# The convolution's sample taps of channel blocks 2 and 3 move from VectorE to TensorE

## The chip, the cores and the metric

One core of one Trainium2 chip runs the whole step. The metric is the device time of one execution in microseconds (us), median over several runs; less is better.

## The reference, cut to what matters

The kernel computes one inference step of a two-layer trunk for 256 prompt frames of one new stream and for 8 x 16 = 128 sample frames of eight running streams, 384 tokens in all. Each layer does this (1024 model channels; `conv_group` and `pool_group` each see 512 channels):

```
h = rms_norm(x, norm_g)
u = einsum('bld,de->ble', h, w_in)
a = u[..., :512] * sigmoid(u[..., 512:1024])
c, new_conv = conv_group(conv_hist, a, conv_w, conv_b, ln_g, ln_b)   # depthwise causal conv, 31 taps, layer norm, silu
z, new_pool = pool_group(pool_hist, u[..., 1024:], ...)              # means over 2, 4, 8, 16 frames, then a 128x128 product per group
x = x + einsum('ble,ed->bld', concat([c, z]), w_out)
x = x + swiglu(rms_norm(x))          # layer 0: dense; layer 1: two of eight experts
```

The depthwise convolution is y[t, ch] = sum over j of 0..30 of w[j, ch] * ext[t + j, ch], where ext is 30 history rows followed by the new rows. Prompt frames have a zero history; each of the eight sample streams has its own 30 history rows and 16 new ones. A layer norm over the 512 channels follows, so no channel of it can be finished before all of the convolution is.

## The kernel before, in words

**Layout.** Channels of the mixer lie on partitions. The 512 convolution channels are four blocks c = 0..3 of 128. `ext` holds for each block 30 zeros, 256 prompt columns, and eight segments of 46 columns (30 history, 16 new): `cext(c)` is the block, `c_sample(c, j, 16)` the eight runs of 16 columns that tap j reads, 46 columns apart. PSUM is `ps`, eight banks of 512 fp32 columns. The sums of block c lie in bank 2 + c: columns 0:256 for the prompt, 256:384 for the samples.

**Who does which taps.** For blocks 0 and 1, VectorE does prompt and sample taps alternately, one instruction per tap (`conv` of the vector program, lines 799 to 823; tap 0 is a multiply at L815, the others a multiply and add into PSUM at L818). For blocks 2 and 3 (`PE_CONV = [2, 3]`), TensorE does the prompt taps: a depthwise tap is a matmul whose stationary operand is a diagonal 128x128 matrix of the tap's weights, which ScalarE writes to `diag` (L636). They are fp32 matmuls (L1254). The sample taps of blocks 2 and 3 are on VectorE, in the call `conv(l, [(2, True), (3, True)], 0, TAPS)` at L945; their sums lie apart from the prompt's, in columns 384:512 of banks 2 and 3.

**Order by hand.** Each engine's program is written out and runs in order; semaphores join them. After the w_in product of a layer, TensorE's order is: `conv(0, 0, TAPS)` (prompt taps of block 2), four groups of state transposes (L1206), `conv(1, 0, 20)` (block 3), eight matmuls for the pooling group (L1268, L1270), `conv(1, 20, TAPS)`, then the mean of the layer norm (four fp32 matmuls with a matrix of 1/512 over the four `y_sb(c)`, L1288), the first w_out slice (`w_out(0, tb)`, 36 matmuls, recorded at L284 to L286), and the mean of squares (L1297). TensorE's wait before the mean is on `z_lo` (the pooled result's low part, VectorE L949), and then on `y_ready` block by block.

VectorE's order is: block 0, block 1, sample taps of blocks 2 and 3, four `z_lo` instructions (L949), then it waits for `mean_done` and subtracts the mean (L956), then three `make_lo` of w_out tiles (L264).

ScalarE's order is: copies of the transposed states to `stage_c` (L675), four `z_hi` (L680), then it waits for `conv_done` (all three calls of the vector `conv`) and for `pe_conv_done`, and copies the four blocks with their bias to `y_sb` (L689, L690, L693). Blocks 2 and 3 take two copies each there, since their prompt and sample sums lie in different banks. After the mean come the squares (L697) and the square root (L701).

GpSimd does the pooling windows and gives `z_in`; SyncE issues the loads and state stores.

Every product of `w_hi`, `w_lo` with `a_hi`, `a_lo` is three fp32r matmuls (`product`, L284 to L286). After the mixer the feed-forward part follows; both layers use the same code up to that point.

Of the kernel before, what the change touches and what calls it, by code (L numbers as in the profile page):

```python
# [22 lines left out]
ACT = mybir.ActivationFunctionType  # L23
AXX = mybir.AxisListType.X

P = 128
D = 1024
KD = D // P
SEQ = 256
NSEQ, DSEQ = 8, 16  # L30
TOK = SEQ + NSEQ * DSEQ
NTB = TOK // P
CH = 512
NCB = CH // P
TAPS = 31
# [32 lines left out]
PE_CONV = [2, 3]  # L68
# [21 lines left out]
def build(nc, a):  # L90
    ctx = ExitStack()
    with ctx:
# [11 lines left out]
        def sem(name):  # L104
# [33 lines left out]
        diag = [place("diag2", 32 * P, offset=at["w_hi"] + 2 * TILE * 4),  # L138
                place("diag3", 32 * P, offset=at["w_lo"] + 2 * TILE * 4)]
# [33 lines left out]
        ps = ctx.enter_context(nc.psum_tensor("ps", [P, 8, 512], F32))  # L173

        def cext(c):
            return ext[:, c * CEXT:(c + 1) * CEXT]
# [5 lines left out]
        def c_sample(c, off, n):  # L182
            return cext(c)[:, CHIST + SEQ:].rearrange("p (s t) -> p s t", t=CSEG)[:, :, off:off + n]
# [4 lines left out]
        def streams(ap):  # L188
            return ap.rearrange("p (s t) -> p s t", t=DSEQ)

        def y_sb(c):
            return ext[:, c * WIN:(c + 1) * WIN]
# [10 lines left out]
        def state_cols(i, c):  # L203
# [8 lines left out]
        S = {n: sem(n) for n in (  # L212

            "x_loaded0 x_loaded1 x_loaded2 const_loaded prm_loaded_sp prm_loaded_act prm_loaded_pool "
            "prm_turned prm_ready mean_w_ready mhalf_ready "

            "ssq_done ms_ready rstd_ready gbc_loaded h_ready ht_done hT_hi hT_lo "

            "blk_done sig_done gated p_done "

# [364 lines left out]
        def _(act):  # L585
# [4 lines left out]
            for l in range(LAYERS):  # L590
# [89 lines left out]
                    act.activation(a_hi[:, (4 + g) * TOK:(5 + g) * TOK], ps[:, Z_BANK[g], 0:TOK], ACT.Copy,  # L680
                                   scale=prm[:, C_PS + 4 * l + g:C_PS + 4 * l + g + 1]).then_inc(S["z_hi"], 1)

                act.wait_ge(S["conv_done"], 3 * (l + 1))
                for c in range(NCB):
                    if c in PE_CONV:
                        act.wait_ge(S["pe_conv_done"], 2 * l + PE_CONV.index(c) + 1)
                    bias = prm[:, C_CB + 4 * l + c:C_CB + 4 * l + c + 1]
                    if c in PE_CONV:
                        act.activation(y_sb(c)[:, 0:SEQ], ps[:, 2 + c, 0:SEQ], ACT.Identity, bias=bias)  # L689
                        act.activation(y_sb(c)[:, SEQ:TOK], ps[:, c, TOK:TOK + P], ACT.Identity, bias=bias)\  # L690
                           .then_inc(S["y_ready"], 1)
                    else:
                        act.activation(y_sb(c), ps[:, 2 + c, 0:TOK], ACT.Identity, bias=bias)\  # L693
                           .then_inc(S["y_ready"], 1)
                for c in range(NCB):
                    act.wait_ge(S["xc_done"], 4 * l + c + 1)
                    act.activation(y_sq(c), y_sb(c), ACT.Square).then_inc(S["sq_done"], 1)  # L697
# [4 lines left out]
                for c in range(NCB):  # L702
                    act.wait_ge(S["xn_done"], 4 * l + c + 1)
                    act.activation(y_sb(c), y_sb(c), ACT.Silu, scale=prm[:, C_LG + 4 * l + c:C_LG + 4 * l + c + 1],
                                   bias=prm[:, C_LB + 4 * l + c:C_LB + 4 * l + c + 1]).then_inc(S["c_done"], 1)
# [22 lines left out]
            for tb in range(NTB):  # L728
                act.activation(gate[:, tb * NE:(tb + 1) * NE], lg[:, tb * NE:(tb + 1) * NE], ACT.Exp,
                               bias=rmax[:, NTB + tb:NTB + tb + 1]).then_inc(S["exp_done"], 1)  # L730
# [30 lines left out]
        def _(dve):  # L761
# [37 lines left out]
            def conv(l, jobs, first, end):  # L799

                if first == 0:
                    dve.wait_ge(S["gated"], 4 * l + max(c for c, _ in jobs) + 1)
                    dve.wait_ge(S["hist_ready"], 2 * NCB * (l + 1))
                for j in range(first, end):
                    for c, sample in jobs:
                        if not sample:
                            o, src = ps[:, 2 + c, 0:SEQ], cext(c)[:, j:j + SEQ]
                        else:

                            o = streams(ps[:, c, TOK:TOK + P] if c in PE_CONV else ps[:, 2 + c, SEQ:TOK])  # L810
                            src = c_sample(c, j, DSEQ)
                        col = C_CW + (l * TAPS + j) * NCB + c
                        w = prm[:, col:col + 1]
                        if j == 0:
                            ins = dve.tensor_scalar(o, src, w, None, ALU.mult)  # L815
                        else:
                            dve.wait_ge(S["conv_step"], steps[0] - len(jobs) + 1)
                            ins = dve.scalar_tensor_tensor(out=o, in0=src, scalar=w, in1=o, op0=ALU.mult, op1=ALU.add)  # L818
                        ins.then_inc(S["conv_step"], 1)
                        steps[0] += 1  # L820
                if end == TAPS:
                    dve.wait_ge(S["conv_step"], steps[0])
                    dve.sem_inc(S["conv_done"], 1)
# [81 lines left out]
            for l in range(LAYERS):  # L905
# [36 lines left out]
                conv(l, [(1, False), (1, True)], 0, 7)  # L942
                gated(l, 3)
                conv(l, [(1, False), (1, True)], 7, TAPS)
                conv(l, [(2, True), (3, True)], 0, TAPS)  # L945
                for g in range(NCB):
                    dve.wait_ge(S["z_hi"], 4 * l + g + 1)
                    o = (4 + g) * TOK
# [58 lines left out]
            for tb in range(NTB):  # L1007
                cols = slice(tb * NE, (tb + 1) * NE)
                ins = dve.tensor_tensor(lg[:, cols], ps[:, 4, cols], rb[:, :], ALU.add)
# [5 lines left out]
            for tb in range(NTB):  # L1015
# [3 lines left out]
                ins = dve.tensor_tensor(m4(cmp_eq)[:, tb], other, own, ALU.is_equal)  # L1019
            link(ins)  # L1020
            for tb in range(NTB):
                ins = dve.tensor_tensor(cmp_eq[:, tb * NE * NE:(tb + 1) * NE * NE],
                                        cmp_eq[:, tb * NE * NE:(tb + 1) * NE * NE], low[:, :], ALU.mult)
# [11 lines left out]
            for b in range(3):  # L1035
                ins = dve.tensor_scalar(posb[:, b * NTB * NE:(b + 1) * NTB * NE], post[:, :], 1.0, float(P * b),
                                        ALU.subtract, ALU.subtract)
# [10 lines left out]
            for tb in range(NTB):  # L1048
                ins = dve.tensor_scalar(gate[:, tb * NE:(tb + 1) * NE], gate[:, tb * NE:(tb + 1) * NE],
                                        rsum[:, NTB + tb:NTB + tb + 1], None, ALU.mult)  # L1050
# [31 lines left out]
        def _(pe):  # L1082
# [106 lines left out]
            for l in range(LAYERS):  # L1189
                pe_hT(2 * l, range(NTB))  # L1190
                if l == 0:
# [5 lines left out]
                    for i in range(LAYERS):  # L1197
                        n = TAPS * NCB
                        ins = pe.transpose(ps[:, 6, C_CW + i * n:C_CW + (i + 1) * n],
                                           prm_rows[0:n, (1 + i) * P:(2 + i) * P], ident[0:n, 0:n])  # L1200
# [8 lines left out]
                for j in range(12):  # L1209
# [10 lines left out]
                    for k in range(KD):  # L1220
                        o = s * TILE + k * 256 + m * P
# [27 lines left out]
                def conv(i, first, end):  # L1249
                    c = PE_CONV[i]  # L1250
                    pe.wait_ge(S["gated"], 4 * l + c + 1)
                    for j in range(first, end):
                        pe.wait_ge(S["diag_ready"], (2 * l + i) * TAPS + j + 1)
                        ins = pe.matmul(ps[:, 2 + c, 0:SEQ], diag[i][:, j * P:(j + 1) * P], cext(c)[:, j:j + SEQ],  # L1254
                                        start=j == 0, stop=j == TAPS - 1)
                    if end == TAPS:
                        ins.then_inc(S["pe_conv_done"], 1)
                conv(0, 0, TAPS)
                pe.wait_ge(S["gated"], 4 * (l + 1))
                for n in range(NPST, NST):  # L1260
                    states(n)
# [3 lines left out]
                for g in range(NCB):  # L1265
# [4 lines left out]
                    pe.matmul(streams(ps[:, Z_BANK[g], SEQ:TOK]), pool_w[:, g * P:(g + 1) * P],  # L1270
                              p_sample(g, PHIST, DSEQ), start=True, stop=True).then_inc(S["z_done"], 1)
                conv(1, 20, TAPS)

                def w_out(s, tb):
                    for i in range(2):
# [10 lines left out]
                for c in range(NCB):  # L1286
                    pe.wait_ge(S["y_ready"], 4 * l + c + 1)
                    ins = pe.matmul(ps[:, 6, 0:TOK], mean_w[:, :], y_sb(c), start=c == 0, stop=c == NCB - 1)  # L1288
# [218 lines left out]
```

## Time and profile before

| | us |
|---|---|
| median of 3 timed runs | 1452.8 |
| lowest and highest | 1452.46, 1453.05 |
| span of the profiled execution | 1453.4 |
| TensorE busy in it | 1380.2 |
| VectorE busy in it | 1041.2 |
| ScalarE busy in it | 792.8 |

The profiled execution has no time on record apart from its span, which is 0.6 us above the median of the timed runs; its durations can be set against the median as they stand. A matmul's recorded duration includes its run through the array, and the next one starts before it ends; so the pace of a series of matmuls is read from the starts, not from the durations. An fp32 matmul stands as two records (two passes); a transpose stands as one. In a timeline, a row is the start and the length of a merged series, and the bracket is the idle time ahead of it and what ended it.

### The profile page before, as it was taken

The numbers are of one execution on the slowest core, as the hardware profiler recorded it, in microseconds if no ns is written. First come the engines' busy times: TensorE is split into PE (matmuls) and PEld (weight loads), VectorE is DVE, ScalarE is ACT, GpSimd is POOL, SyncE is SP. The second block draws the span as 40 slices with busy tenths as digits, with TensorE's granted clock in tenths as the row PEclk, the third lists the DMA queues.
The fourth block names the chain that finished last, engine by engine and source line by source line (L and its number), as shares of the span: only waits on it lengthen the run. The fifth ranks groups of instructions, "written<-read, shape, count | busy, mean of one in ns | idle before, by whom it ended". The sixth has DMA issues, their size and how long they took to land.

```text
span 1453.4 us, 17788 instructions
## 1 busy us (share of the span) xinstructions
PE 1380.2 (95%) x6492; PEld 1152.1 (79%) x6493; DVE 1041.2 (72%) x1196; ACT 792.8 (55%) x892; POOL 69.2 (5%) x120
## 2 busy tenths in 40 slices
PE   5999899999998989689999999999999999999994
PEld 5986788888887977578888888888888888888883
DVE  4795633333327795568799798898887997997984
ACT  5554322232215553367677677665776766766752
POOL 1050100000000231000000000000000000000000
PEclk9999999999998999799999999999999999999997
DMA  9114433433143114379999999999999999999971
GB/s 314 67 53 159 159 116 119 141 117 117 51 150 98 47 52 124 111 261 366 332 344 358 326 348 363 312 342 367 328 347 321 348 353 324 354 355 323 346 261 70
DMA packets 252825, 343.13 MB, mean 236 GB/s; under 512 B 6252, under 2 KB 222724, under 8 KB 252758
## 3 DMA queue, kind: packets, MB, share of 16 engines
q1 hardware_dynamic: 249542, 335.78, 68.6%
q0 software_dynamic: 1424, 4.31, 1.0%
q10 hardware_dynamic: 1792, 2.18, 0.4%
q8 instruction: 39, 0.64, 0.2%
q14 instruction: 28, 0.23, 0.0%
HBM read 339.01 MB, written 3.23 MB: 235 GB/s over the span
## 4 chain that ended last, share of the span: by engine, by line
PE 85%; DVE 10%; ACT 2%; issue 1%; DMA 1%; POOL 0%; SPq 0%; DVEq 0%; POOLq 0%; ACTq 0%
PE ps L284 26%; PE ps L286 25%; PE ps L285 25%; DVE ps L818 5%; PE ps L1173 3%; PE ps L1120 2%; DVE w_lo L264 1%; DMA raw<-in_w_in 1%; PE ps L1184 1%; PE ps L1186 1%; PE ps L1288 1%; DVE ext L778 1%; ACT ext L504 1%; DVE x L900 1%; DVE a_lo L785 1%
## 5 line engine op out<-in xcount | busy, mean ns | idle before, releaser
L264 DVE TENSOR_TENSOR w_lo<-raw,w_hi 128x2048 fp32r<-128x2048 f32 x317 | 717.2, 2288 | 126.9 <-ACT w_hi L260 126.7
L260 ACT ACTIVATE w_hi<-raw 128x2048 fp32r<-128x2048 f32 x317 | 596.3, 1916 | 4.9 <-DMA raw<-in_w_in 4.1
L284 PE MATMUL ps<-w_hi,a_hi 128*128 128x512 f32 x1064 | 419.8, 395 | 8.2 <-DVE ft_lo L838 5.5
L286 PE MATMUL ps<-w_hi,a_lo 128*128 128x512 f32 x1064 | 415.7, 391 | 0.0
L285 PE MATMUL ps<-w_lo,a_hi 128*128 128x512 f32 x1064 | 415.7, 391 | 0.0
L543 ACT ACTIVATE ft_hi<-ps 128x256 fp32r<-128x256 f32 x121 | 46.5, 385 | 390.5 <-PE ps L1120 390.5
L284 PEld LDWEIGHTS ps<-w_hi,a_hi 128*128 128x128 f32 x1064 | 200.6, 189 | 54.3 <-issue 8.4
L286 PEld LDWEIGHTS ps<-w_hi,a_lo 128*128 128x128 f32 x1064 | 200.5, 188 | 42.0
L285 PEld LDWEIGHTS ps<-w_lo,a_hi 128*128 128x128 f32 x1064 | 200.7, 189 | 41.3 <-issue 0.6
L284 PE MATMUL ps<-w_hi,ft_hi 128*128 128x512 f32 x484 | 200.9, 415 | 0.0
L286 PE MATMUL ps<-w_hi,ft_lo 128*128 128x512 f32 x484 | 191.5, 396 | 0.0
L285 PE MATMUL ps<-w_lo,ft_hi 128*128 128x512 f32 x484 | 191.1, 395 | 0.0
L838 DVE TENSOR_TENSOR ft_lo<-ps,ft_hi 128x256 fp32r<-128x256 f32 x121 | 51.0, 421 | 146.7 <-ACT ft_hi L543 146.7
L818 DVE SCALAR_TENSOR_TENSOR ps<-ext,prm,ps 128x256 f32<-128x256 f32 (+1 forms) x360 | 109.9, 397 | 0.0
L286 PEld LDWEIGHTS ps<-w_hi,ft_lo 128*128 128x128 f32 x484 | 91.3, 189 | 20.7
L285 PEld LDWEIGHTS ps<-w_lo,ft_hi 128*128 128x128 f32 x484 | 91.9, 190 | 16.4
L284 PEld LDWEIGHTS ps<-w_hi,ft_hi 128*128 128x128 f32 x484 | 92.1, 190 | 16.0
L284 PE MATMUL ps<-a_hi,w_hi 128*128 128x384 f32 x192 | 66.3, 345 | 6.6 <-DVE a_lo L785 6.6
L1377 POOL TENSOR_TENSOR stat<-stat,mhalf 128x1 f32<-128x1 f32 x15 | 12.2, 817 | 1187.0 <-DVE stat L771 1187.0
L285 PE MATMUL ps<-a_lo,w_hi 128*128 128x384 f32 x192 | 65.4, 341 | 0.0
L286 PE MATMUL ps<-a_hi,w_lo 128*128 128x384 f32 x192 | 65.3, 340 | 0.0
L832 DVE TENSOR_TENSOR act_b<-ps,silu 128x256 f32<-128x256 f32 x121 | 50.5, 417 | 8.8 <-ACT silu L536 8.8
(151 smaller groups left out, 957.7 us busy)
## 6 DMA issues: line engine op xcount, KB each, us to landing
raw<-in_moe_w_gate SPq DMA_DIRECT2D x88, 1024.0 KB, 7.5
raw<-in_moe_w_up SPq DMA_DIRECT2D x88, 1024.0 KB, 8.3
raw<-in_moe_w_down SPq DMA_DIRECT2D x88, 1024.0 KB, 7.5
raw<-in_w_in SPq DMA_DIRECT2D x12, 1024.0 KB, 12.0
raw<-in_dense_w_gate SPq DMA_DIRECT2D x11, 1024.0 KB, 5.4
raw<-in_dense_w_up SPq DMA_DIRECT2D x11, 1024.0 KB, 5.4
raw<-in_dense_w_down SPq DMA_DIRECT2D x11, 1024.0 KB, 5.0
raw<-in_w_out SPq DMA_DIRECT2D x8, 1024.0 KB, 5.1
```

Of the source, the lines that this page charges most:

```text
L260: act.activation(slot(w_hi, s), slot(raw, s), ACT.Copy).then_inc(hi_ready[s], 1)
L264: dve.tensor_tensor(slot(w_lo, s), slot(raw, s), slot(w_hi, s).bitcast(F32), ALU.subtract)\
L284: pe.matmul(out, lh, rh, start=start, stop=False)
L285: pe.matmul(out, lh, rl, start=False, stop=False)
L286: return pe.matmul(out, ll, rh, start=False, stop=stop)
L504: act.activation(ext[:, tb * D:(tb + 1) * D], x[:, tb * D:(tb + 1) * D], ACT.Square, accum_out=stat[:, tb:tb + 1]).then_inc(S["ssq_done"], 1)
L543: act.activation(ft_hi[:, b * FT:(b + 1) * FT], ps[:, f.bank(l), 0:FT], ACT.Copy)\
L818: ins = dve.scalar_tensor_tensor(out=o, in0=src, scalar=w, in1=o, op0=ALU.mult, op1=ALU.add)
L832: dve.tensor_tensor(act_b[:, :], ps[:, f.bank(l), FT:2 * FT], silu[:, :], ALU.mult)\
L838: dve.tensor_tensor(ft_lo[:, b * FT:(b + 1) * FT], ps[:, f.bank(l), 0:FT], ft_hi[:, b * FT:(b + 1) * FT].bitcast(F32), ALU.subtract)\
L1120: ins = pe.transpose(ps[:, f.bank(l), i * P:(i + 1) * P], act_b[:, i * P:(i + 1) * P], ident[:, :])
L1173: ins = pe.matmul(ps[:, 2 + i, (k % 4) * P:(k % 4 + 1) * P], h[:, tb * D + k * P:tb * D + (k + 1) * P], onehot[:, tb * P:(tb + 1) * P], st ...
```

## The change

The 31 sample taps of block 2 and of block 3 leave VectorE. TensorE does them as matmuls with the same diagonal matrices, 128 columns each, after the prompt taps of the same block, into columns 256:384 of the same bank. The wait on `hist_ready` goes with them. `conv_done` is now waited for at two per layer, and each of blocks 2 and 3 is copied to `y_sb` by one 384-column instruction instead of two.

```
ScalarE
-                act.wait_ge(S["conv_done"], 3 * (l + 1))
+                act.wait_ge(S["conv_done"], 2 * (l + 1))
                 for c in range(NCB):
                     if c in PE_CONV:
                         act.wait_ge(S["pe_conv_done"], 2 * l + PE_CONV.index(c) + 1)
                     bias = prm[:, C_CB + 4 * l + c:C_CB + 4 * l + c + 1]
-                    if c in PE_CONV:
-                        act.activation(y_sb(c)[:, 0:SEQ], ps[:, 2 + c, 0:SEQ], ACT.Identity, bias=bias)
-                        act.activation(y_sb(c)[:, SEQ:TOK], ps[:, c, TOK:TOK + P], ACT.Identity, bias=bias)\
-                           .then_inc(S["y_ready"], 1)
-                    else:
-                        act.activation(y_sb(c), ps[:, 2 + c, 0:TOK], ACT.Identity, bias=bias)\
-                           .then_inc(S["y_ready"], 1)
+                    act.activation(y_sb(c), ps[:, 2 + c, 0:TOK], ACT.Identity, bias=bias).then_inc(S["y_ready"], 1)
VectorE
-                            o = streams(ps[:, c, TOK:TOK + P] if c in PE_CONV else ps[:, 2 + c, SEQ:TOK])
+                            o = streams(ps[:, 2 + c, SEQ:TOK])
...
-                conv(l, [(2, True), (3, True)], 0, TAPS)
TensorE
                     for j in range(first, end):
                         pe.wait_ge(S["diag_ready"], (2 * l + i) * TAPS + j + 1)
-                        ins = pe.matmul(ps[:, 2 + c, 0:SEQ], diag[i][:, j * P:(j + 1) * P], cext(c)[:, j:j + SEQ],
-                                        start=j == 0, stop=j == TAPS - 1)
-                    if end == TAPS:
-                        ins.then_inc(S["pe_conv_done"], 1)
+                        pe.matmul(ps[:, 2 + c, 0:SEQ], diag[i][:, j * P:(j + 1) * P], cext(c)[:, j:j + SEQ],
+                                  start=j == 0, stop=j == TAPS - 1)
+
+                def conv_samples(i):
+
+                    c = PE_CONV[i]
+                    pe.wait_ge(S["hist_ready"], 2 * NCB * (l + 1))
+                    for j in range(TAPS):
+                        ins = pe.matmul(streams(ps[:, 2 + c, SEQ:TOK]), diag[i][:, j * P:(j + 1) * P],
+                                        c_sample(c, j, DSEQ), start=j == 0, stop=j == TAPS - 1)
+                    ins.then_inc(S["pe_conv_done"], 1)
                 conv(0, 0, TAPS)
+                conv_samples(0)
...
                 conv(1, 20, TAPS)
+                conv_samples(1)
```

## Rows read from the trace of the kernel before

**Rows 1.** The chain that ended last, layer 0: start, length (us), what.
```profile
94.89 0.61 DVE ps L815 x2
95.50 15.51 DVE ps L818 x60
...
111.16 0.63 DVE a_lo L949
...
111.87 5.46 PE ps L1288 x8
117.33 0.43 PE ps L284
...
118.11 0.23 PE ps L286
...
125.83 2.59 PE ps L1297 x8
```

**Rows 2.** Timeline of TensorE, layer 0, from the convolution to the mean.
```profile
76.80 13.55 PE L1254 MATMUL ps<-ext,diag 128*128 128x256 f32 x62
90.18 1.91 PE L1206 MATMUL ps<-ident,ext 128*122 128x128 f32 x16
91.93 8.80 PE L1254 MATMUL ps<-ext,diag 128*128 128x256 f32 x40
100.57 0.59 PE L1268 MATMUL ps<-ext,pool_w 128*128 128x256 f32 x2
101.00 0.38 PE L1270 MATMUL ps<-ext,pool_w 128*128 128x128 f32 x2
101.22 0.60 PE L1268 MATMUL ps<-ext,pool_w 128*128 128x256 f32 x2
...
103.19 4.91 PE L1254 MATMUL ps<-ext,diag 128*128 128x256 f32 x22
111.87 5.46 PE L1288 MATMUL ps<-ext,mean_w 128*128 128x384 f32 x8 [3.77 <-DVE a_lo L949]
```

**Rows 3.** Windows of layer 0: stretch, length, busy time of each engine, granted clock, DMA.
```profile
108.00:112.00 4.00, 0.23 (x2) 0.16 (x1) 3.84 (x14) 0.91 (x2) 0.00 (x0) 0.88 0.00 0
112.00:117.40 5.40, 5.40 (x9) 2.95 (x10) 1.38 (x4) 1.38 (x5) 0.00 (x0) 0.50 0.00 0
```

**Rows 4.** The gather of layer 1 (L1173), its place in the chain: fp32, 128 columns.
```profile
702.93 5.36 PE ps L1173 x48
```

**Rows 5.** L1173 in windows: TensorE's matmul and weight-load busy time, granted clock, DMA.
```profile
702.70:708.20 5.50, 5.43 (x48) 5.36 (x48) 1.00 1.09 353
610.10:614.00 3.90, 3.86 (x18) 3.90 (x19) 0.50 0.00 0
614.00:618.70 4.70, 4.63 (x32) 4.44 (x31) 0.76 0.89 280
```

**Rows 6.** Line L1173 from 702 to 712 us: ns least, median, most.
```profile
L1173 PEld LDWEIGHTS ps<-ext x48: 187/192/193, 702.5 to 707.9; 128*128 128x128 f32 x48
```

**Rows 7.** Timeline of ScalarE, layer 0.
```profile
94.95 1.08 ACT L675 ACTIVATE stage_c<-ps 122x512 f32<-122x512 f32 x2 [4.82 <-POOL ext L1445]
98.12 0.59 ACT L675 ACTIVATE stage_c<-ps 76x512 f32<-76x512 f32 x1 [2.08 <-DMA out_new_conv_sample<-stage_c]
99.69 0.59 ACT L675 ACTIVATE stage_c<-ps 30x512 f32<-30x512 f32 x1 [0.97 <-DMA out_new_conv_sample<-stage_c]
101.42 2.55 ACT L680 ACTIVATE a_hi<-ps,prm 128x384 fp32r<-128x384 f32 x4 [1.15 <-PE ps L1270]
111.09 1.05 ACT L693 ACTIVATE ext<-ps,prm 128x384 f32<-128x384 f32 x2 [7.12 <-DVEq L823]
```

**Rows 8.** Timeline of VectorE, layer 1, the same place.
```profile
525.39 15.59 DVE L818 SCALAR_TENSOR_TENSOR ps<-ext,prm,ps 128x128 f32<-128x128 f32 x60
...
547.35 1.95 DVE L956 TENSOR_TENSOR ext<-ext,ps 128x384 f32<-128x384 f32 x4 [4.02 <-PE ps L1288]
```

**Rows 9.** Timeline of TensorE, layer 1, the mean.
```profile
541.86 5.46 PE L1288 MATMUL ps<-ext,mean_w 128*128 128x384 f32 x8 [3.77 <-DVE a_lo L949]
```

## The prediction

> **What bounds the kernel now.** I read the table of engines first: TensorE is busy for 1380.2 of 1453.4 us, so nearly everywhere a microsecond of TensorE is a microsecond of the kernel. The exceptions are the stretches where it waits, and the question is whether the changed taps lie in one. The chain of the first layer [rows 1] says yes: the last thing ahead of the layer norm's mean is VectorE's 62 sample taps of blocks 2 and 3, 94.89 to 111.01, then one `z_lo` (L949), then the mean on TensorE at 111.87. From there on the chain is TensorE's: the mean to 117.33, the first w_out slice to 125.83, the mean of squares for 2.59 us. So the 16 us that leave VectorE are on the path. The reader should not take them as the gain: what counts is how late TensorE is without them.
>
> The timeline of TensorE [rows 2] answers that. It works without a gap from 76.80 on and is idle for only 3.77 us before the mean. Its last series ahead of the gap starts at 103.19 with 22 records. The pace of these taps is the distance from the first series to the next: (90.18 - 76.80) / 62 = 0.216 us per record, so a following instruction could start at 103.19 + 22 x 0.216 = 107.94.
>
> The gap has a second cost. The granted clock falls from 0.88 to 0.50, 1.2 GHz, in the windows around the mean [rows 3], after TensorE has sat idle. The mean takes 5.46 us where the mean of squares, the same eight records of 384 columns, takes 2.59 us; and w_out's 36 matmuls take 125.83 - 117.33 = 8.50 us where the steady pace, (125.83 - 118.11) / 34 = 0.227, would make 8.18 [rows 1]. Idle time and slow clock together are what TensorE could win in a layer: 3.93 (107.94 to 111.87) + 2.87 + 0.32 = 7.12 us.
>
> **What the change removes.** VectorE loses two L815 and 60 L818 per layer, 94.89 to 111.01. Nothing takes their place there: VectorE waits for `z_hi`, then for the mean, and its three `make_lo` stay behind the mean. ScalarE loses two 128-column copies per layer; they were hidden or will be.
>
> **What it adds.** TensorE gets 2 x 31 fp32 products of 128 columns per layer, with a stationary load for each record. The trace has no such tap, but has three near rows. The gather of layer 1 is the nearest: fp32, full 128x128 stationary operand changed each time, 128 columns, accumulating, 48 records in 5.36 us of chain at clock 1.00 [rows 4, 5]: 0.112 per record, 0.223 per product, 6.92 us for 31. The pooling group's sample product reads eight runs of 16 columns out of longer segments, as the new taps do: 101.00 to 101.22, 0.22 per product [rows 2], 6.82 us for 31. The lower bound is half the pace of the 256-column taps, 0.108 per record, 6.69 us. I take 6.87, between the two rows of the right width. The clock will hold: in the gather's first run it stood at 0.50 and rose to a mean of 0.76 in the next window while nothing but such records ran [rows 5], so a dense series of them does not let it fall.
>
> The Trainium skill ("TensorE: Matmul & The Clock Gate", Part 3, The mechanism) says that a weight load overlaps matmuls in flight only when it goes to other row groups, which would expose each load here. By this trace it does not hold for this form: 48 loads of 192 ns, 9.2 us, lie within the gather's 5.36 us [rows 4, 6]. What it would make of the time is the second rival.
>
> **The sum.** The moved work comes in two portions of 6.87 us. The first, behind block 2, delays the state transposes, the pooling products and block 3. The transposes start at 97.05 instead of 90.18, the first group is done 0.44 later, and ScalarE's stage copies begin at 97.5 instead of 94.95 and, by the same spacing, end at 102.8 [rows 7]; the first pooling product needs its bank at 100.57 + 6.87 = 107.44, so they stay hidden by over 4 us (the state stores with them). The pooling products end at 110.06, `z_hi` by about 110.8, `z_lo` begins to be ready at once after that; blocks 0 to 2 are copied to `y_sb` by 112.4. None of this is late, for TensorE itself goes on to 107.94 + 2 x 6.87 = 121.68 before it may take the mean.
>
> Block 3's copy then starts, about 0.55 us (half of 1.05 for two [rows 7]) to 122.3; the mean of blocks 0 to 2 takes three quarters of 2.59, to 123.6, so the copy is hidden by over 1 us. Without that cover it would cost its 0.6. TensorE was not idle, so the mean runs at full clock: end at 121.68 + 2.59 = 124.27, against 117.33 before, 6.94 later. w_out starts at full pace and gives back 0.32. Net: 6.62 us later per layer (2 x 6.87 added, 7.12 absorbed). Squares, root, reciprocal and the rest hang on the mean and shift with it: `xc` and the `make_lo` of w_out tiles are queued behind the mean on VectorE, the weight loads behind those on SyncE, each with its old distance.
>
> Layer 1 has the same shape to a hundredth: 60 taps of 15.59 us, the same 3.77 gap, the same 5.46 mean, VectorE waiting 4.02 for it [rows 8, 9]. So the sum is 2 x 6.62 = 13.2. Set against the profiled execution, 1453.4 becomes 1466.6; that span is 0.6 above the median, and against the median it is 1452.8 + 13.2 = 1466.0. Bounds: at 6.69 per portion 0.7 less, 1465.3; at 6.92 it is 0.2 more, 1466.2.
>
> **The rivals.** *The short runs slow the tap.* A new tap reads eight runs of 16 columns at offsets that change with j, one series of 62 where the trace shows single products. If each run lost a quarter of its time, a portion would take 8.6 us, 3.4 more per layer and 6.9 in all: 1472.9; the slowest pace of such a record in the trace, 18 in 3.90 us at half clock [rows 5], would bring 1466.0 + 4 x 6.6 = 1492. Against it: the pooling product, with the same runs, shows none of it. The Trainium skill ("SBUF — State Buffer", Door 1) says that accesses which cross to a new 16-byte line pay; a run of 16 words can touch five lines instead of four, which by the page speaks for this rival, though no row here shows it.
>
> *The loads are exposed.* A load of 0.192 us ahead of each of the 62 records of a portion is 11.9 us, 47.6 for the four portions: 1513.6. The gather speaks against it, as said.
>
> *The mean stays slow.* If something, block 3's copy above all, opens a gap so that the clock is still or again at 0.50, the mean costs 2.87 more and w_out 0.32: 1466.0 + 6.4 = 1472.4. TensorE has no idle time planned, so I give it little.
>
> *Not slower: the taps cost one record each.* The transposes of the same width are one record per 128 columns: 16 in 1.75 us, 0.109 each [rows 2]. If a tap took that, a portion would be 3.39, the two 6.78, and 7.12 is absorbed: 0.3 less per layer, 1452.1, no measurable change. The turning point is a tap of 7.12 / 62 = 0.115 us; under it the removal of VectorE's wait would win. Against it: every fp32 product in the trace that isn't a transpose has two records.
>
> **How the numbers follow.** Forecast 0.87, short runs 0.05, exposed loads 0.02, slow mean 0.02, one record 0.02, and 0.02 for a gain from a source that I don't see. 0.2% is 2.9 us, about what a measurement of this kernel can tell. All cases but the last two are slower by more: slower 0.96; within, 0.02; faster, 0.02. The time is the forecast's, 1466.0. The range starts a microsecond below its lower bound (small waits at engine hand-overs that I took from single rows) and reaches half way to the short-run and slow-mean cases, 1464.2 to 1469.5; what lies outside is under 2 in 10.
>
> **What would show it.** Right: TensorE without a gap from 76.8 to the mean, which starts near 121.7 in layer 0, with clock 1.00 and 2.6 us long; each series of 62 new records 6.9 us long; VectorE idle from about 94.7 until `z_hi`, and idle again until the mean ends near 124.3; TensorE about 14 us busier in each layer than before. Wrong: new records at over 0.13 us each or under 0.10; a gap ahead of the mean; a bracket on the pooling products that names ScalarE's copies or the stores. The prediction fails as a whole if anything between the mean of one layer and the w_in of the next has slack that absorbs a shift: I assume none, since all of it hangs on the mean.

## The result, and the profile after

The changed kernel takes 1470.2 us (median of four, 1469.7 to 1470.4), the kernel before 1452.6 in the same comparison: ratio 1.0123, 95% interval 1.0109 to 1.0138, 17.6 us slower. The forecast was slower, 1466.0, with a range to 1469.5; the sign and the mechanism were right and the size was short by 4.

TensorE's timeline in layer 0, the same stretch as [rows 2]:

```profile
78.11 13.55 PE L1247 MATMUL ps<-ext,diag 128*128 128x256 f32 x62
91.49 7.22 PE L1255 MATMUL ps<-ext,diag 128*128 128x128 f32 x62
98.55 1.91 PE L1199 MATMUL ps<-ident,ext 128*122 128x128 f32 x16
100.30 8.80 PE L1247 MATMUL ps<-ext,diag 128*128 128x256 f32 x40
...
111.56 4.91 PE L1247 MATMUL ps<-ext,diag 128*128 128x256 f32 x22
116.31 7.21 PE L1255 MATMUL ps<-ext,diag 128*128 128x128 f32 x62
123.36 2.75 PE L1290 MATMUL ps<-ext,mean_w 128*128 128x384 f32 x8
```

The two rows at L1255 are new. From the start of one series to the next are 98.55 - 91.49 = 7.06 and 123.36 - 116.31 = 7.05 us, and there is no bracket ahead of the mean: TensorE never idles, and the mean takes 2.75 us instead of 5.46. VectorE's timeline in the same layer:

```profile
110.41 2.58 DVE L942 SCALAR_TENSOR_TENSOR a_lo<-ps,prm,a_hi 128x384 fp32r<-128x384 f32 x4 [14.44 <-ACT a_hi L680]
126.14 1.95 DVE L949 TENSOR_TENSOR ext<-ext,ps 128x384 f32<-128x384 f32 x4 [13.15 <-PE ps L1290]
...
137.54 2.55 DVE L954 RECIPROCAL sgm<-sgm 128x384 f32<-128x384 f32 x1 [2.85 <-ACT sgm L695]
```

VectorE's 16 us of taps have become 14.44 us of waiting for the pooled products, and another 13.15 us of waiting for the mean. ScalarE's timeline shows what was called cover in the prediction:

```profile
99.27 1.09 ACT L675 ACTIVATE stage_c<-ps 122x512 f32<-122x512 f32 x2 [7.80 <-PE ps L1199]
102.44 0.59 ACT L675 ACTIVATE stage_c<-ps 76x512 f32<-76x512 f32 x1 [2.08 <-DMA out_new_conv_sample<-stage_c]
103.79 0.59 ACT L675 ACTIVATE stage_c<-ps 30x512 f32<-30x512 f32 x1 [0.76 <-DMA out_new_conv_sample<-stage_c]
109.79 2.55 ACT L680 ACTIVATE a_hi<-ps,prm 128x384 fp32r<-128x384 f32 x4 [5.42 <-PE ps L1271]
112.24 1.52 ACT L688 ACTIVATE ext<-ps,prm 128x384 f32<-128x384 f32 x3
123.56 0.58 ACT L688 ACTIVATE ext<-ps,prm 128x384 f32<-128x384 f32 x1 [9.81 <-PE ps L1255]
```

The stage copies end at 104.4, over 4 us ahead of the first pooling product (108.94), and the last block's copy runs beside the mean of the other three. Both were hidden.

A useful measure is the stretch from the first prompt tap on TensorE to the reciprocal (L961 before, L954 after): both ends hang on nothing outside. Before, it is 129.06 - 76.80 = 52.26 us and, in layer 1, 52.31; after, 59.43 and 59.44. That is 14.3 us for both layers where 13.2 were forecast. The spans differ by 14.9 (1453.4 and 1468.3), the medians by 17.6. So about 1 us is an error in the terms of the sum, and some 3 us lie between the one execution that the sum was read from and the median.

### The profile page after: what moved, and what is told of

Its sections match the earlier page's. It is cut to its first block, busy times and chain, and to the rows that moved or that the text cites. A ratio compares the mean times of both kernels' runs of the same rounds, so it can differ in the third digit from the quotient of the medians.

```text
span 1468.3 us, 18152 instructions
## 1 busy us (share of the span) xinstructions
PE 1402.2 (95%) x6740; PEld 1176.8 (80%) x6741; DVE 1009.5 (69%) x1072; ACT 793.0 (54%) x888; POOL 69.3 (5%) x120
## 3 DMA queue, kind: packets, MB, share of 16 engines
q10 hardware_dynamic: 1792, 2.18, 0.4%
## 4 chain that ended last, share of the span: by engine, by line
PE 91%; DVE 4%; ACT 2%; issue 1%; DMA 1%; POOL 0%; SPq 0%; DVEq 0%; POOLq 0%; ACTq 0%
PE ps L284 26%; PE ps L286 25%; PE ps L285 25%; PE ps L1247 4%; PE ps L1166 3%; PE ps L1255 2%; PE ps L1113 2%; DVE w_lo L264 1%; DMA raw<-in_w_in 1%; PE ps L1177 1%; PE ps L1179 1%; DVE ext L772 1%; ACT ext L504 1%; DVE x L894 1%; DVE a_lo L779 1%
## 5 line engine op out<-in xcount | busy, mean ns | idle before, releaser
L812 DVE SCALAR_TENSOR_TENSOR ps<-ext,prm,ps 128x256 f32<-128x256 f32 x240 | 78.7, 417 | 0.0
```

## The experiments

Fifteen runs follow: ten edited kernels, the changed kernel once more, and four more of the kernel before. They fall into four groups, each timed beside the kernel before on the same chip; its median was 1451.9, 1451.7, 1452.1 and 1452.2. "Convolution to mean's end" is the time from the first prompt tap on TensorE to VectorE's subtraction of the mean; it is 40.57 us in the first trace of the kernel before and 48.03 in that of the changed one.

**Both kernels once more, and three further traces of the kernel before.** No edit.

> The kernel before, unchanged, once more. The measured change is +17.6 us by the medians but +14.9 by the two profiled spans, and the shift between convolution start and mean is 7.4 to 7.5 us in each layer of the traces. Theory A (the sum was right but for the size of two terms, and the profiled execution of before was a long one): the timed executions of the kernel before have spans near 1450.8, about 2.6 under the profiled 1453.4, and a second trace has its convolution stages unchanged (mean 5.5 us at clock 0.50, gap 3.8 us) but other stretches shorter. Theory B (the profile's own overhead differs between kernels): spans of timed executions are 1453.4 again.

> The changed kernel once more, to see how far stretches vary that have nothing to do with the change (start to w_in 76.80 against 78.11, dense part 0.63 longer, last expert 1.6 shorter in the pair of traces). Theory A: 1470, span 1468.3, 62 sample records in 7.06 us in both layers again, mean 2.75 us. Theory B (an own slow-down of the changed kernel outside the convolution): the same stretches differ from the kernel before in the same direction again.

> A third trace of the kernel before. Theory A (the cost of the idle gap ahead of the mean differs from execution to execution with the moment at which the clock falls): the stretch from convolution to mean's end lies between 38.0 and 40.6 us in each layer with the granted clock of the mean between 0.5 and 1.0, and everything else outside the places where TensorE idles is the same to 0.1 us. Theory B: the stretch is 40.57 in both layers again.

> A fourth trace of the kernel before, hoping for one of its short executions (its timed spans reach from 1448.7 to 1453.6). Theory A: a span S has a sum of the two stretches from convolution to mean's end and of the first dense unit that accounts for most of 1453.4 - S. Rival: the difference lies in one stall elsewhere.

> A fifth trace of the kernel before, for the same: with a span under 1449.5, both means should run at a granted clock near 1.00 and end near 38 us after the convolution's start.

The mean of each layer in the timelines of TensorE. The second trace ("again" in the table):

```profile
112.07 4.34 PE L1288 MATMUL ps<-ext,mean_w 128*128 128x384 f32 x8 [3.76 <-DVE a_lo L949]
539.09 5.46 PE L1288 MATMUL ps<-ext,mean_w 128*128 128x384 f32 x8 [3.76 <-DVE a_lo L949]
```

The fourth trace, the one with the shortest span:

```profile
112.21 4.49 PE L1288 MATMUL ps<-ext,mean_w 128*128 128x384 f32 x8 [3.76 <-DVE a_lo L949]
539.43 4.21 PE L1288 MATMUL ps<-ext,mean_w 128*128 128x384 f32 x8 [3.76 <-DVE a_lo L949]
```

| trace of the kernel before | span | mean, layers 0 and 1 | conv. to reciprocal, both layers | later part of dense stage |
|---|---|---|---|---|
| first (predicted from) | 1453.4 | 5.46, 5.46 | 104.6 | 294.0 |
| again | 1451.0 | 4.34, 5.46 | 103.2 | 292.5 |
| third | 1453.3 | 5.46, 5.46 | 104.6 | 294.1 |
| fourth | 1449.0 | 4.49, 4.21 | 101.7 | 292.4 |
| fifth | 1450.5 | 4.26, 5.46 | 103.1 | 292.4 |

(The last column runs from VectorE's first addition into x after layer 0's mixer to the first one ahead of layer 1.) The gap is 3.76 or 3.77 us each time; what differs is how long the mean is slow after it. Windows of the fourth trace of the kernel before (stretch, length, busy time of the five engines, granted clock, DMA):

```profile
108.00:112.00 4.00, 0.46 (x3) 0.05 (x1) 3.84 (x14) 0.57 (x2) 0.00 (x0) 1.00 0.00 0
112.00:114.00 2.00, 1.79 (x3) 1.17 (x4) 1.69 (x4) 1.73 (x6) 0.00 (x0) 0.54 0.00 0
114.00:116.00 2.00, 2.00 (x5) 1.00 (x4) 0.00 (x0) 0.00 (x0) 0.00 (x0) 0.60 0.00 0
116.00:118.00 2.00, 2.00 (x10) 1.47 (x9) 1.26 (x3) 0.67 (x2) 0.00 (x0) 1.00 0.00 0
```

Here the clock fell to the 1.2 GHz level only as the gap ended and was back at 2.4 GHz within 4 us; in [rows 3] it stayed at 0.50 through all of 112.0 to 117.4.

The main point of theory A of the first repeat held: the timed executions of the kernel before span 1448.7 to 1453.6, and each is 1.8 us shorter than its own time, so the profiled span of 1453.4 belongs to an execution of 1455.2 us, near the top of that kernel's times (1450.3 to 1456.1 in all its runs). One detail did not hold: in the repeat the mean was not 5.5 us in both layers.

The third trace came out as its theory B said, 40.57 us from convolution to mean's end in both layers, as in the first. The fourth has the other outcome and bears out its theory A: of the 4.4 us between its span and the first's, 2.9 lie in the two stretches and 1.6 in the dense stage, with no stall elsewhere; what is left nearly cancels. At the start of that stage the granted clock is 0.50 from 173 to 175 us in the first and third trace and 1.00 in the other three. The expectation for the fifth trace, that in a span under 1449.5 both means run near full clock, does not hold: in the fourth trace, at 1449.0, they took 4.49 and 4.21. Set against the changed kernel's two stretches, 118.9 us, the fourth trace is 17.2 us shorter and the first 14.3.

The Trainium skill ("TensorE: Matmul & The Clock Gate", Part 1) says that the number of matmuls that run slow at a kernel's start varies from run to run of the same kernel. Behind a gap in the middle of a kernel the traces show the like, 4.21 to 5.46 us for the same eight records.

The repeat of the changed kernel has a median of 1469.4, span 1467.3 and the same 48.04 us in both layers. Its four timed runs lie within 0.8 us of one another, where the kernel before spreads over 4.3 to 5.8 us in each group. Those are few runs; versions further down that have no gap either but stall elsewhere spread over 4 to 6 us. Start to convolution is 77.5 and 78.1 in the two traces of the changed kernel, 76.7 to 77.2 in the five of the kernel before.

**Leave the taps out.** Output incomplete, as said; the edit on VectorE:

```
-                conv(l, [(2, True), (3, True)], 0, TAPS)
```

> Leaves out the sample taps of blocks 2 and 3 altogether, so its output isn't the reference's. Theory A: TensorE runs from 76.8 to the mean without a gap, the mean starts near 107.9 and takes 2.75 us at clock 1.00; per layer 3.93 + 2.75 + 0.3 = 7.0 us less than the kernel before, 14.0 in all: 1438.6. It is the bound on what any placement of these taps can win. Rival (another wait takes the place of the one removed: pooled results, ScalarE's copies): the mean starts later than 108.5 and the gain is under 12.

Measured 1440.9, 0.9925 of before (0.9911 to 0.9938). TensorE's timeline:

```profile
77.84 13.55 PE L1253 MATMUL ps<-ext,diag 128*128 128x256 f32 x62
...
104.23 4.91 PE L1253 MATMUL ps<-ext,diag 128*128 128x256 f32 x22
108.98 2.74 PE L1287 MATMUL ps<-ext,mean_w 128*128 128x384 f32 x8
```

The mean starts 31.14 us after the convolution (31.14 was read from the kernel before as 107.94 - 76.80) and VectorE begins to subtract it at 33.93. The stage is what was said. The gain is 11.0 where 14.0 was expected, and that is the same 3 us again: the expectation took the gap and the slow clock of the first trace as the price in the median. Nothing else took the wait's place. In this trace the stretch from convolution to reciprocal is 45.33 us in both layers. The kernel before is 6.9 us longer per layer in its first trace, 6.4 in the mean of the five and 5.4 at the least: that is what there is to absorb.

**Half of the change.** Block 2's samples on TensorE, block 3's on VectorE:

```
-                conv(l, [(2, True), (3, True)], 0, TAPS)
+                conv(l, [(3, True)], 0, TAPS)
...
                 conv(0, 0, TAPS)
+                conv_samples(0, TAPS).then_inc(S["pe_conv_done"], 1)
```

> Half of the change: the sample taps of block 2 on TensorE, those of block 3 stay on VectorE. TensorE bounds: from the kernel without these taps, 33.93 us from the convolution's start to the mean's end, plus 62 x 0.114 = 7.06 gives 40.99 per layer, and 1440.9 + 14.1 = 1455.0 in all, half way between the kernel without the taps and the changed one; 3 above the kernel before. Rival (the gain of the overlap is there already with half): below 1451.9. VectorE should end early, idle of some 6 us before z_lo.

Measured 1455.5, ratio 1.0027 (1.0016 to 1.0037). Convolution to mean's end is 40.99 and 40.98, as expected to the last digit. With 0, 31 and 62 taps per layer on TensorE the medians are 1440.9, 1455.5 and 1469.4: 14.6 and 13.9 us a step, where 2 x 7.06 is 14.1. TensorE's time alone sets all three; VectorE is idle ahead of `z_lo` in the last two, for 2.11 us with half of the change (some 6 were expected) and 14.44 with all of it.

**Fill the gap with useless work.** The kernel before with, in each layer:

```
                 conv(1, 20, TAPS)
+                for j in range(16):
+                    ins = pe.matmul(ps[:, 5, SEQ:TOK], diag[1][:, j * P:(j + 1) * P], cext(3)[:, j:j + P],
+                                    start=True, stop=True)
+                ins.then_inc(S["pe_conv_done"], 1)
```

> The kernel before with 16 fp32 matmuls of 128 columns more on TensorE in the idle gap ahead of the mean of each layer; their sums go to unused PSUM columns. Theory A (idle time there lets the clock fall, and the slow mean and the slow start of w_out are the price): the mean runs at clock 1.00 and takes 2.75 us, 3.0 us per layer less, 6 in all: 1446.6. Rival (the slow mean is a matter of its operands, not of the idle time): no change, 1452.6, mean still 5.5.

TensorE's timeline, and further down the same engine among the experts:

```profile
109.32 3.73 PE L1274 MATMUL ps<-ext,diag 128*128 128x128 f32 x32
113.26 2.82 PE L1292 MATMUL ps<-ext,mean_w 128*128 128x384 f32 x8 [0.20 <-DVE a_lo L949]
...
1019.59 0.49 PE L284 MATMUL ps<-w_hi,a_hi 128*128 128x512 f32 x1 [2.43 <-issue]
```

In the mixer the theory is right: without idle time the mean takes 2.82 us on the same operands, the granted clock is 1.00, the stretch to mean's end is 37.93 and 37.92, 2.6 us under the first trace of before. The time is not: 1453.8, ratio 1.0013 (1.0004 to 1.0022), slower where 6 us less was expected. The trace shows where it went. The two stretches to the reciprocal are 98.6 us, 4.8 under the mean of the kernel before. Lost are 1.3 us ahead of the convolution, 1.5 between the two stretches (the clock is slow at the start of the dense stage, as in the first trace of before) and 1.4 behind them. In the last part lies the last row: among the experts TensorE stands for 2.43 us and waits for nothing that the chain or the bracket names. No trace of the kernels with none, 31 or 62 taps on TensorE has that row.

**A longer gap.** The kernel before, four taps of both sample blocks done twice:

```
+                conv(l, [(2, True), (3, True)], 0, 4)
+                dve.wait_ge(S["conv_step"], steps[0])
                 conv(l, [(2, True), (3, True)], 0, TAPS)
```

> The kernel before, with the first four taps of both sample blocks done twice on VectorE, so that TensorE idles about 2.3 us longer ahead of each mean (gap 6.1 instead of 3.8 us). Theory A (in the kernel before the clock falls in only part of the executions, or late, and the spread of its times from 1450.3 to 1456 is mostly that): with the longer gap it falls always, so the mean takes 5.5 us in both layers, the timed runs lie within 2 us of one another, and the median is 1455.2 (the slow executions of the kernel before) plus 2 x 2.3 = 1459.8, 8 above the kernel before. Rival (the spread comes from elsewhere): median 1451.8 + 4.6 = 1456.4 and a spread of 5 us as before.

```profile
114.03 4.72 PE L1290 MATMUL ps<-ext,mean_w 128*128 128x384 f32 x8 [5.95 <-DVE a_lo L951]
543.80 4.87 PE L1290 MATMUL ps<-ext,mean_w 128*128 128x384 f32 x8 [5.95 <-DVE a_lo L951]
```

Measured 1456.6, 4.5 more than before, spread 2.7 us. The theory's number (1459.8) and its mean of 5.5 us are wrong and the rival's median (1456.4) is right: the added time is the added gap, 2 x 2.18, and no more. The spread is nearer the theory's 2 us than the rival's 5. In layer 0 the granted clock was 0.88 in 108 to 112 us, 0.50 to 116, 0.53 to 118 and 1.00 after that: much of the slow stretch lay in the longer gap itself, where it costs nothing, and it ended 3.8 us after the mean's start. That the median of before is below its first trace because the clock "falls in only part of the executions" is not so; it falls in every one of the five, and what varies is when and for how long.

**Contiguous reads.** The changed kernel with 128 columns in one run for each sample tap (the sample outputs are others):

```
-                                        c_sample(c, j, DSEQ), start=j == 0, stop=j == TAPS - 1)
+                                        streams(cext(c)[:, j:j + P]), start=j == 0, stop=j == TAPS - 1)
```

> The changed kernel, but each sample tap reads 128 columns in one run instead of eight runs of 16, so the sample outputs aren't the reference's. Theory A (0.114 us per record is the pace of any dense series of fp32 records of 128 columns with a new stationary operand, runs or not): 62 records in 7.06 us again, time 1469.4 as the changed kernel. Rival (the short runs cost the 2% over the gather's 0.112, or more): a series in 6.9 or less, 0.6 us less in all, or up to 1.5.

```profile
90.12 7.08 PE L1255 MATMUL ps<-ext,diag 128*128 128x128 f32 x62
97.04 1.91 PE L1199 MATMUL ps<-ident,ext 128*122 128x128 f32 x16
```

A series now takes 97.04 - 90.12 = 6.92 us, 0.1116 per record, the gather's pace of [rows 4]; with the eight runs it was 7.06, 0.1139. The rival is right: the short runs cost 2%, 0.56 us in all four series. The medians, 1468.8 and 1469.4, differ by as much, but they are from two chips and that alone would not be clear of noise. The direction is that of the rule of the Trainium skill cited in the prediction ("SBUF — State Buffer", Door 1); the size is under a tenth of the 6.9 us that I had priced.

**Only some taps on TensorE.** Ten or fourteen taps of block 2 go to TensorE; VectorE adds the rest into the same columns of bank 4, after TensorE has left it:

```
-                conv(l, [(2, True), (3, True)], 0, TAPS)
+                conv(l, [(3, True)], 0, NSPLIT)
+                dve.wait_ge(S["pe_conv_done"], 2 * l + 1)
+                conv(l, [(2, True), (3, True)], NSPLIT, TAPS)
...
                 conv(0, 0, TAPS)
+                conv_samples(0, NSPLIT).then_inc(S["pe_conv_done"], 1)
```

> Only taps 0 to 9 of block 2's samples go to TensorE, the other 21 and all of block 3 stay on VectorE, which adds to the sums in the same bank; the output is the reference's. Theory A: TensorE has 20 records more, 33.93 + 2.28 = 36.2 us from the convolution to the mean's end, VectorE is ready at about the same time, the clock stays at 1.00: 2.3 per layer over the kernel without the taps, 1445.5, 6.4 under the kernel before. Rival (as with the 16 filler matmuls, where the trace showed the mean 2.6 us earlier per layer and the timed runs no gain): 1450 to 1454, with the loss in stretches outside the mixer.

> As the version with ten taps of block 2 on TensorE, but fourteen. TensorE bounds: 33.93 + 28 x 0.114 = 37.1 us from convolution to mean's end, clock 1.00; 1440.9 + 2 x 3.2 = 1447.3 without a stall elsewhere. With ten taps the trace has a 3.1 us stall of TensorE near 1017 us that ends with nothing awaited. Theory A (that stall depends on where the code lies, not on the mixer): it may be absent here, and then the median is 1447 to 1448. Rival (any kernel with some TensorE taps and VectorE taps has it): 1450 to 1452.

With ten, TensorE's timeline, in the mixer and among the experts:

```profile
110.75 2.82 PE L1300 MATMUL ps<-ext,mean_w 128*128 128x384 f32 x8
...
1017.34 0.79 PE L285 MATMUL ps<-w_hi,a_hi 128*128 128x512 f32 x1 [3.11 <-issue]
```

Convolution to mean's end is 36.55 with ten and 37.13 with fourteen (36.2 and 37.1 expected). The medians are 1449.4, ratio 0.9983 (0.9973 to 0.9994), and 1449.9, ratio 0.9987 (0.9977 to 0.9996): both faster than the kernel before, by under 0.2%, and 3.9 and 2.6 us over the expectation. The eleven times with ten taps fall in groups, the lowest five from 1447.3 to 1448.5 and the highest four from 1452.1 to 1453.1. The stall is in the trace again, 3.11 us with ten taps and 3.33 with fourteen.

What the stall costs is seen on VectorE, in the distance between two of its additions into x at the same places of the expert loop. First the kernel before, then the version with ten taps:

```profile
1009.04 1.41 DVE L893 SCALAR_TENSOR_TENSOR x<-ps,gate,x 128x512 f32<-128x512 f32 x2
1057.84 1.41 DVE L893 SCALAR_TENSOR_TENSOR x<-ps,gate,x 128x512 f32<-128x512 f32 x2
...
1002.19 1.41 DVE L894 SCALAR_TENSOR_TENSOR x<-ps,gate,x 128x512 f32<-128x512 f32 x2
1057.14 1.41 DVE L894 SCALAR_TENSOR_TENSOR x<-ps,gate,x 128x512 f32<-128x512 f32 x2
```

The distance is 48.80 us before and 54.95 with ten taps. The mixer won what was planned: its two stretches to the reciprocal are 95.9 us, 7.5 under the mean of the kernel before. The loop then lost 6.15 of it in the traced execution, which is one of the long ones.

**Shift the code.** The version with ten taps, and 24, 64 or 112 moves more to a register in TensorE's program ahead of its wait for the router's mask:

```
+            pad = pe.alloc_register("pad")
+            for i in range(24):
+                pe.reg_mov(pad, i)
             pe.wait_ge(S["mask_ready"], 1)
```

> The version with ten taps of block 2 on TensorE, with 24 register moves more in TensorE's program while it waits for the router's mask. Theory A (the stall of TensorE near 1017 us in the three kernels with 20 to 32 more matmul records comes from where the code of the expert part lies): with the code shifted the stall is absent in at least one of the three shifts, and there the median is 1445.5 to 1447.5. Rival (the stall belongs to these kernels' timing): present in all three, medians 1449 to 1450.

> The same with 64 register moves. Theory A: absent in at least one of the three shifts, median there 1445.5 to 1447.5. Rival: present in all, 1449 to 1450.

> The same with 112 register moves, which puts the code behind about where 31 taps on TensorE put it. Theory A: no stall, 1445.5 to 1447.5 if the moves fit in TensorE's wait of 3.1 us, up to 2 more if they don't. Rival: 1449 to 1450, stall near 1017.

Medians 1451.5, 1451.8 and 1451.1, and the stall stands in all three traces (3.77, 3.17 and 3.16 us, at 1015 to 1017). That looks like the rival's case, but the runs do not test the theory, for the traces show no shifted code. The profile has a DMA queue that carries nothing but instructions, q8. Behind the added moves its first three transfers come after the same numbers of TensorE records (matmuls and weight loads) in all four versions: 5382, 5618 and 5902 without the moves, 5380, 5620 and 5894 with 112. The transfers are some 256 records apart where TensorE does little else, and in the version with fourteen taps, 32 records longer ahead of that place, they come 16 to 49 records earlier in its program from the third transfer on. So 112 instructions more should be seen; they are not.

The same queue says what goes with the stall. Its line on the page of the kernel before, on that of the version with ten taps, and, of the latter, between 1010 and 1020 us:

```profile
q8 instruction: 39, 0.64, 0.2%
...
q8 instruction: 48, 0.79, 0.2%
...
q8 instruction: 2, 0.03, 1.5%
```

The six kernels with the stall have 48 transfers each, the others 39 to 41. The difference lies in the expert loop: between 1018 and 1200 us q8 moves nothing in any kernel without the stall and six transfers or more in each with it, as if its second round had to bring its code in anew. One transfer begins 0.1 to 0.9 us after the start of the stall (with the filler 0.6 before it) and has ended before TensorE goes on. That TensorE stands because it waits for its code is an inference from this; no run takes the transfer away. The place of the code may well decide it after all: the kernels with the stall have 80 to 128 TensorE records more ahead of the loop than the kernel before, those without it 0, 248 or 496, and 248 and 496 are close to whole multiples of the 256 between transfers.

Short and long executions are not told apart by whether the stall is there. In each of the three kernels most of the ten times lie in two groups some 4 us apart, about 1447 to 1448.6 and 1451.7 to 1453, with one or two between in two of them. The traces:

| version | time of the traced execution | stall | granted clock in the 6 us behind it | distance of the additions |
|---|---|---|---|---|
| fourteen taps | 1449.9 | 3.33 | 1.00 | 52.42 |
| ten, 24 moves | 1449.5 | 3.77 | 0.72 | 54.51 |
| ten, 64 moves | 1451.9 | 3.17 | 0.53 | 54.90 |
| ten, 112 moves | 1452.7 | 3.16 | 0.51 | 55.00 |
| ten | 1453.1 | 3.11 | 0.51 | 54.95 |
| filler | 1452.6 | 2.43 | 1.00 | 51.50 |

The stall is in all of them, and the clock behind it differs. No trace shows the shortest group of the version with ten taps, so what its executions look like is not shown.

## Why the prediction was wrong

**Right.** What bounds the kernel and what follows: VectorE's taps were on the chain, TensorE without them could not start the mean before 107.9 (31.14 us after the convolution, seen in the kernel without the taps), and the moved taps cost TensorE more than the wait that they end. The state copies, the stores, the pooling part and block 3's copy stayed hidden. The mean ran at full clock. Layer 1 was like layer 0. Of the rivals, exposed loads, a slow mean and one record per tap did not happen; the short runs did slow the tap, by 2%.

**Mis-sized terms, 1.1 us.** The portion of 6.87 us measured 7.06: four times 0.19 is 0.8. The pooling product, from which I read that short runs cost nothing, is a single pair of records between two of 256 columns, where 0.005 us a product cannot be seen. And the mean was put at 2.59 us from the chain, which counts from the end of the matmul ahead; from start to end it is 2.75, twice 0.16. With both, the sum is 14.3, what the first pair of traces gives.

**The step that failed: what is absorbed, 7.12 us a layer, set against the median.** 3.19 of it (2.87 + 0.32) was the slow clock behind the gap, read from one execution in which the mean was slow for its whole length in both layers. In the other four traces that is so in both layers once and in one layer twice. Less is lost to the clock in the median of the kernel before, so the change wins less back. The kernel without the taps measures the term itself: against it the median of the kernel before is 11.0 us longer, 5.5 a layer where the prediction had 7.12. The added work is 1469.4 - 1440.9 = 28.5 us where the four portions were put at 27.5. So of the 4.2 us between 17.5 and the forecast 13.2, 3.2 are the absorbed time and 1.0 the added. Over the five traces the two stretches of the kernel before average 103.4 us, against 118.9 after: 15.4 us.

With it went the sentence "that span is 0.6 above the median". I compared a span with a time. A timed execution here is 1.8 us longer than its span, so the profiled one was 3.3 us above the kernel's later median of 1451.9, and the sum could not be carried over by adding 13.2 to 1452.8. Taken on its own it gives a span of 1466.6 for the changed kernel, against 1468.3 and 1467.3.

**Still open.** The mean span of the traces is 1451.4 us before and 1467.8 after, 16.4 more. Of that 15.4 are the two stretches, 0.9 the time to the convolution and 1.5 the time between the stretches; from layer 1's reciprocal to the end the changed kernel is 1.5 shorter (892.8 and 892.9 against 893.9 to 894.7). The rest up to 17.5 (1469.4 less 1451.9) is that the five traced executions of the kernel before lie above its median. The time between the stretches goes with the clock: the later dense stage takes 294.0 us where the clock is slow at its start and 292.4 where not; in the changed kernel it was slow in both traces, in the kernel before in two of five. Why the clock falls there in one execution and not in the next is not shown, nor why the start is longer: the one attempt to set the clock by the gap, the longer gap, gave a smaller effect than expected. That the stall near 1017 us is a wait for code is an inference as well; it is in no trace of the two kernels compared here.

## What to carry to other kernels

An engine's idle gap is worth its length plus what the clock takes behind it, and the second part must not be read from one trace: look at several, or take the bound without it, before pricing work moved into the gap. Move as much as fills the gap, not the whole block: 31 taps here cost 7.06 us a portion on TensorE, the gap was 3.8, and ten taps gained a little where 31 lost some 4 us and 62 lost 17.5. And look beyond the stage that was changed: with ten taps the mixer won 7.5 us in the trace, and a stall in the expert loop, which no edit touched, took most of it. Never set a span against a time without knowing what lies between them.

## What the runs showed of the hardware

- The same gap of 3.76 us was followed by the same eight matmuls in 4.21 to 5.46 us in five executions; 2.75 without a gap, 4.7 to 4.9 after one of 5.95.
- An fp32 record of 128 columns costs 0.1116 us with a new stationary operand each time, and 0.1139 when its moving operand is eight runs of 16 columns.
- On VectorE a chain of dependent taps in PSUM costs 0.26 us each when two chains alternate and 0.39 alone, as the timeline of the kernel with half of the change shows:

```profile
96.12 11.71 DVE L818 SCALAR_TENSOR_TENSOR ps<-ext,prm,ps 128x128 f32<-128x128 f32 x30
```

- TensorE stood for 2.4 to 3.8 us at one place of a long loop, with nothing awaited that the profile names, in six kernels that have 20 to 32 matmul records more in each layer than the kernel before. They are the ones in which the instruction queue q8 makes 48 transfers instead of 39 to 41; one falls at the stall.
- Behind that stall the granted clock stayed at 1.00 in two traces and was at 0.51 to 0.72 for 6 us in four; stall and clock together cost 2.7 to 6.2 us against the same place of the kernel before.
